# The first tap of a depthwise convolution, moved from ScalarE to VectorE

## What was changed

VectorE makes the first tap with its bias as a `tensor_scalar` out of PSUM, and then the other three taps as before. ScalarE's `act_tap` and its semaphore go; `v_cv` now counts 4 operations a piece in place of 3.

```diff
-        def act_tap(e, h, i):
-            f0 = fpair("xa", h, i)
-            e.wait_ge(p_xa, 3 * h + i + 1)
-            if h >= 1 and i == 0:
-                e.wait_ge(v_w, 2 * h)
-            e.activation(out=xc[:, 770 * i:770 * i + 770].rearrange("p (b n) -> p b n", n=385),
-                         in_=pslice(f0, 1024).rearrange("p (b n) -> p b n", n=512)[:, :, 1:386], func=AF.Identity,
-                         scale=par[:, P_CW + h * 4 + 1:P_CW + h * 4 + 2], bias=par[:, P_CB + h:P_CB + h + 1]).then_inc(a_tap)
...
         def dve_conv(e, h, i):
             xcp = xc[:, 770 * i:770 * i + 770].rearrange("p (b n) -> p b n", n=385)
             src = pslice(fpair("xa", h, i), 1024).rearrange("p (b n) -> p b n", n=512)
-            e.wait_ge(a_tap, 3 * h + i + 1)
+            e.wait_ge(p_xa, 3 * h + i + 1)
+            if h >= 1 and i == 0:
+                e.wait_ge(v_w, 2 * h)
+            e.tensor_scalar(out=xcp, in0=src[:, :, 1:386], scalar1=par[:, P_CW + h * 4 + 1:P_CW + h * 4 + 2],
+                            scalar2=par[:, P_CB + h:P_CB + h + 1], op0=ALU.mult, op1=ALU.add).then_inc(v_cv)
             for j, tp in enumerate((0, 2, 3)):
-                if j > 0:
-                    e.wait_ge(v_cv, 9 * h + 3 * i + j)
+                e.wait_ge(v_cv, 12 * h + 4 * i + j + 1)
                 e.scalar_tensor_tensor(out=xcp, in0=src[:, :, tp:tp + 385], scalar=par[:, P_CW + h * 4 + tp:P_CW + h * 4 + tp + 1], in1=xcp,
                                        op0=ALU.mult, op1=ALU.add).then_inc(v_cv)
```

More of the change, by code:

```diff
@@ L136, in build_nc @@
             "g_idz", "g_ident", "g_ones", "g_negh", "g_pad", "g_rstd", "g_vrs", "g_ors")]
-        a_cs, a_e1, a_sp, a_ssq, a_xm, a_gv, a_tap, a_u, a_gb, a_ga, a_gate, a_a, a_a2, a_sq, a_osq = [sem(n) for n in (
-            "a_cs", "a_e1", "a_sp", "a_ssq", "a_xm", "a_gv", "a_tap", "a_u", "a_gb", "a_ga", "a_gate", "a_a", "a_a2", "a_sq", "a_osq")]
+        a_cs, a_e1, a_sp, a_ssq, a_xm, a_gv, a_u, a_gb, a_ga, a_gate, a_a, a_a2, a_sq, a_osq = [sem(n) for n in (
+            "a_cs", "a_e1", "a_sp", "a_ssq", "a_xm", "a_gv", "a_u", "a_gb", "a_ga", "a_gate", "a_a", "a_a2", "a_sq", "a_osq")]
         v_cst, v_csb, v_mod, v_gm, v_ms, v_xs, v_xm, v_gx, v_bt, v_bst, v_mv, v_ve, v_vh = [sem(n) for n in (
@@ L166, in freed_by @@
         def freed_by(kind, h, i):
-            return {"v": (a_gv, h + 1), "bt": (v_bt, 8), "gx": (v_gx, 1), "xa": (v_cv, 9 * h + 3 * i + 3), "u": (a_u, 2 * h + i + 1),
+            return {"v": (a_gv, h + 1), "bt": (v_bt, 8), "gx": (v_gx, 1), "xa": (v_cv, 12 * h + 4 * i + 4), "u": (a_u, 2 * h + i + 1),
                     "gb": (a_gb, 2 * h + i + 1), "ga": (a_ga, 2 * h + i + 1), "mix": (v_fin, 2 * h + i + 1)}[kind]
@@ L407, in act_program @@
                     act_v(e, 2 * g - 3)
[L408 to L412, removed]
                 if g <= 6:
@@ L420, in act_program @@
             act_v(e, 15)
-            act_tap(e, 0, 2)
             act_u(e, 0, 0)
@@ L446, in act_program @@
                 act_a2(e, h, 0)
-                if h < 7:
-                    act_tap(e, h + 1, 0)
                 act_a(e, h, 1)
-                if h < 7:
-                    act_tap(e, h + 1, 1)
                 act_a2(e, h, 1)
-                if h < 7:
-                    act_tap(e, h + 1, 2)
                 act_root(e, h, 0)
@@ L473, in dve_cast @@
         def dve_cast(e, h):
-            e.wait_ge(v_cv, 9 * h + 9)
+            e.wait_ge(v_cv, 12 * h + 12)
             if h >= 1:
@@ L481, in dve_w @@
             e.wait_ge(a_gate, 12 * (s // 2) + 9 + 3 * (s % 2))
-            e.wait_ge(v_cv, 9 * (s // 2) + 9)
+            e.wait_ge(v_cv, 12 * (s // 2) + 12)
             e.scalar_tensor_tensor(out=ti[:, 0:NV], in0=ti[:, 0:NV], scalar=1.0, in1=xc[:, 0:NV], op0=ALU.add, op1=ALU.mult).then_inc(v_w)
```

## The computation

```python
def short_conv(xa, w, b):
    L = xa.shape[1]
    xp = jnp.pad(xa, ((0, 0), (CONV_PAD_LEFT, CONV_WIDTH - 1 - CONV_PAD_LEFT), (0, 0)))
    y = xp[:, 0:L] * w[0]
    for k in range(1, CONV_WIDTH):
        y = y + xp[:, k:k + L] * w[k]
    return y + b

def rglru_direction(xc, h0, wa, ba, wx, bx, lam, reverse):
    ...
    r = jax.nn.sigmoid(jnp.einsum('blhi,hij->blhj', xh, wa) + ba).reshape(Bn, L, LRU_WIDTH)
    i = jax.nn.sigmoid(jnp.einsum('blhi,hij->blhj', xh, wx) + bx).reshape(Bn, L, LRU_WIDTH)
    log_a = -LRU_C * r * jax.nn.softplus(-lam.astype(jnp.float32))
    a = jnp.exp(log_a)
    u = jnp.sqrt(-jnp.expm1(2.0 * log_a)) * (i * xc)
    a_cum, h = lax.associative_scan(_lin_combine, (a, u), reverse=reverse, axis=1)
```

## Baseline

| | before |
|---|---|
| time, median of 3 runs | 719.03 us (718.96 to 719.38) |
| time of the profiled execution | 719.03 us |
| span of its slowest core (core 3) | 717.5 us |
| spans of the 8 cores | 711.8 to 717.5 us |
| mean granted TensorE clock, by core | 0.895 to 0.907 |
| busy: PE / VectorE (DVE) / ScalarE (ACT) / GpSimd (POOL) | 71% / 66% / 53% / 10% |

### Its profile

How to read it: one execution, slowest core, us unless ns; L and a number is a source line. 1 busy time by engine, 2 the same in 40 slices (tenths; PEclk the granted TensorE clock), 3 DMA queues, 4 the chain that set the end, 5 groups by cost and what they waited for, 6 DMA issues and landing times.

```text
span 717.5 us, 7493 instructions; the slowest of 8 cores (711.8 to 717.5 us)
## 1 busy us (share of the span) xinstructions
PE 510.9 (71%) x2498; PEld 244.1 (34%) x2498; DVE 472.6 (66%) x449; ACT 380.5 (53%) x380; POOL 72.1 (10%) x108
## 2 busy tenths in 40 slices
PE   1133999999767767767767767767768109999994
PEld 1122555544333333333333333333333003444441
DVE  1114799744239948958957957957957995277554
ACT  2214756326478478478488487587587840022111
POOL 3002322210000000000000000000000000011000
PEclk9999999999889989989988988988988757999998
DMA  8999943033213213213222322321100993066422
GB/s 171 181 206 254 213 94 30 0 28 32 22 16 30 22 16 29 23 15 28 24 44 22 31 44 19 34 45 15 16 29 3 157 231 108 1 217 223 166 102 115
DMA packets 54150, 54.83 MB, mean 76 GB/s; under 512 B 40032, under 2 KB 40032, under 8 KB 54112
## 3 DMA queue, kind: packets, MB, share of 16 engines
q0 software_dynamic: 43888, 22.29, 26.8%
q1 hardware_dynamic: 10224, 32.06, 13.0%
HBM read 66.14 MB, written 10.49 MB: 107 GB/s over the span
## 4 chain that ended last, share of the span: by engine, by line
PE 62%; DVE 12%; ACT 8%; issue 8%; DMA 7%; another core or an unknown queue 2%; DVEq 0%; POOL 0%; SPq 0%; ACTq 0%; POOLq 0%
PE ps L727 22%; PE ps L769 16%; PE ps L717 10%; PE ps L707 7%; DVE xc L470 7%; DMA adaW<-ada_w 6%; PE ps L759 5%; ACT tr L351 2%; ACT xc L307 2%; PE ps L782 2%; DMA ti<-yspill 2%; DVE xcb L477 1%; ACT L323 1%; ACT gub L323 1%
## 5 line engine op out<-in xcount | busy, mean ns | idle before, releaser
L727 PE MATMUL ps<-xmT,wr 128*128 128x512 bf16 x768 | 189.3, 405 | 29.8 <-ACT gub L323 28.4
L470 DVE SCALAR_TENSOR_TENSOR xc<-ps,par,xc 128x770 f32<-128x770 f32 x72 | 72.7, 1019 | 89.5 <-ACT xc L307 84.1
L727 PEld LDWEIGHTS ps<-xmT,wr 128*128 128x128 bf16 x768 | 78.5, 103 | 137.1 <-issue 60.4
L717 PE MATMUL ps<-xmT,wr 128*128 128x388 bf16 x384 | 80.2, 374 | 45.2 <-DVE xc L470 45.2
L769 PE MATMUL ps<-xmT,V 128*128 128x512 bf16 x256 | 62.2, 387 | 30.2 <-DMA ti<-yspill 30.0
L759 PE MATMUL ps<-xcb,wg 128*128 128x512 bf16 (+1 forms) x160 | 46.3, 399 | 36.6 <-DVE xcb L477 21.1
L717 PEld LDWEIGHTS ps<-xmT,wr 128*128 128x128 bf16 x384 | 41.5, 109 | 83.3 <-issue 63.2
L225 POOL DMA_DIRECT2D wr<-w_in x32 | 28.2, 881 | 326.0 <-PE ps L727 220.7
L351 ACT ACTIVATE ti<-ps,der 128x1024 f32<-128x1024 f32 (+1 forms) x48 | 41.2, 899 | 36.6 <-PE ps L759 36.3
L707 PE MATMUL ps<-W,xmT 128*128 128x512 bf16 x256 | 57.8, 384 | 1.1 <-DVE Bt L577 0.7
L351 ACT ACTIVATE tr<-ps,der 128x1024 f32<-128x1024 f32 (+1 forms) x48 | 40.7, 907 | 13.6 <-PE ps L759 13.5
(11 more groups left out here) (94 smaller groups left out, 674.9 us busy)
## 6 DMA issues: line engine op xcount, KB each, us to landing
xin<-x SPq DMA_DIRECT2D x16, 512.0 KB, 11.3
wr<-w_in POOLq DMA_DIRECT2D x32, 256.0 KB, 5.5
out<-tr SPq DMA_DIRECT2D x16, 512.0 KB, 2.9
adaW<-ada_w POOLq DMA_DIRECT2D x3, 2048.0 KB, 34.1
xmT<-w_out POOLq DMA_DIRECT2D x2, 2048.0 KB, 26.0
gub<-x SPq DMA_DIRECT2D x8, 512.0 KB, 4.0
a<-x SPq DMA_DIRECT2D x8, 512.0 KB, 4.3
W<-w_in POOLq DMA_DIRECT2D x1, 2048.0 KB, 60.8
```

The costliest lines, as they stand in the source:

```text
L470: e.scalar_tensor_tensor(out=xcp, in0=src[:, :, tp:tp + 385], scalar=par[:, P_CW + h * 4 + tp:P_CW + h * 4 + tp + 1], in1=xcp, op0=ALU.mul ...
L717: m = e.matmul(pslice(c + b * 512, 388), lhsT=wr[:, k * 128:(k + 1) * 128], rhs=xmT[:, k * XP + o:k * XP + o + 388], start=(k == 0), stop= ...
L727: m = e.matmul(pslice(c + b * 512, 512), lhsT=wr[:, slot * 1024 + k * 128:slot * 1024 + (k + 1) * 128], rhs=xmT[:, k * XP + o:k * XP + o + ...
```

## Expected

In the heads no engine was taken as full; VectorE idled for ScalarE's first tap. 719 us less 33.5 us over seven heads plus 1.5 us in the opening stage gave 687 us, range 679 to 697.

## On the chip

New time over old: 0.9535, so faster.

| | before | after |
|---|---|---|
| time, median of 5 runs | 718.96 us (717.2 to 719.38) | 685.21 us (684.03 to 686.04, and 696.57) |
| ratio to before | | 0.9535, 95% interval 0.9514 to 0.9556 |
| span of core 3 | 717.5 us | 680.5 us |
| granted TensorE clock of core 3, mean | 0.903 | 0.927 |
| period of a head, core 3: cast to cast, mean of the five steps from head 1 to head 6 | 54.6 us | 49.4 us |

The kernel is 4.65% faster, 33.4 us of 718.96. The profiled execution of after took 696.57 us, with a lower granted clock on cores 6 and 7 (at most 0.902, spans over 694 us, against 678.5 to 682.0 us on the other six cores), so it is left out of the ratio, and what is read from its trace is of core 3, the core of the rows before, or a mean of cores 0 to 3.

A forecast was written before the change was run, and what follows sets the result against it.

The forecast's parts named there:

- What bounds the heads: In the heads, no engine is full; VectorE idles for ScalarE's first tap, 84.1 us of such waits over the run.
- the strongest case for the other side: VectorE itself limits the heads, so 24 added passes of 1.12 us cost 27 us: 746 us; slower was given 0.04.
- The size per head: From the first conv-input matmul to the cast, 4.5 us less a head, or 5.0 us; seven heads give 32 to 35 us.
- The open point: Third pair's conv-input matmuls in a head: 4.84 us again, or 2.7 us if the shorter pause lets TensorE run faster.
- ScalarE would not hold it back: ScalarE, rid of three taps of 0.98 us and a wait, reaches its roots and next gates some 6 us earlier.
- The opening stage: Before the heads' steady run, head 0's three taps join VectorE's queue: 1.5 us added, 3.3 us at most.

## Afterwards

### Why the prediction was right

The main cause: VectorE's convolution waited for ScalarE's first tap, which stood behind two Exp passes in ScalarE's in-order program although its input had been in PSUM for some 4.5 us. With only that late start put back into the changed kernel (waits alone, the tap still on VectorE) the time was 729.55 us, where the kernel before took 722.94 us on the same chip, and the period of a head, from the cast of its convolution to the next head's, went from 49.4 back to 54.6 us.

- **What bounds the heads: right.** The prediction said that no engine was full and that VectorE idled for the tap. The 84.1 us of waits for ScalarE went to none, and 24.8 us of waits for the matmuls came instead. VectorE got 24 more passes of 1.07 us and the kernel was faster all the same, so the strongest case for the other side (746 us, VectorE the limit) did not occur. In the Trainium skill, the page "Perfetto Trace Analysis", section "Optimizing Scalar/DVE Operations", says that moving work from VectorE to ScalarE may make sense if VectorE is saturated. That condition did not hold here: VectorE was busy for 66% of the span, and with work given back to it the kernel was 4.65% faster.
- **The size per head: right where it was placed.** The prediction put 4.5 to 5.0 us into the stretch from a head's first conv-input matmul to its cast. That stretch went from 21.4 to 16.7 us, by 4.8 us (mean of heads 1 to 6, cores 0 to 3). A piece of four passes took 355.31 - 350.92 = 4.4 us, where 4.5 had been assumed. The open point, whether the third pair of conv matmuls takes 4.84 or 2.7 us, came out as both in turn: 4.46 and 2.79 us in every other head. The period fell by a little more, 54.6 to 49.4 us; some 0.3 to 0.4 us a head lie behind the cast, which the sum did not have. The seven heads together gave 34.9 us (cores 0 to 3), the upper end of 32 to 35.
- **ScalarE would not hold it back: right, with little to spare.** The prediction had ScalarE at its roots some 6 us earlier; they start 5.8 us earlier (19.1 to 13.3 us after the head's first conv-input matmul), and the first gate then waits for VectorE, 5.7 us over seven heads on core 3. With passes of the tap's size put back on ScalarE at the old places, and VectorE untouched, a head took 50.0 us in place of 49.4, and ScalarE was the later one. With the taps left on ScalarE but moved forward among the Exp passes, the kernel took 0.9656 of the time before: most of the gain comes with ScalarE's load unchanged, though its third tap no longer waits for matmuls there either.
- **The opening stage: mis-sized.** The prediction took 1.5 us, at most 3.3 us, for head 0's taps in VectorE's queue. The cast of head 0 came 2.8 us later (149.0 to 151.8 us, mean of cores 0 to 3). With head 0's taps left on ScalarE it came at 149.3 us, and the kernel took 0.9508 of the time before in place of 0.9535. That difference is within the uncertainty, so it isn't shown that these 2.8 us cost time.
- **Not in the sum: the part behind the last cast**, 1.9 us shorter in the mean of cores 0 to 3 (3.6 us on core 3, 1.1 us on core 0). This was read from the traces and not tried.

In the mean of cores 0 to 3 the parts add up to the change of the span: +2.8 us to the first cast, -34.9 us over the seven heads, -1.9 us behind them, together -34.0 us (714.6 to 680.6). The prediction had +1.5 and -33.5 us, and 687 us in all; the time is 685.21 us. That it came this close is in part luck: the gain of the heads and the opening cost were both taken 1.3 to 1.4 us too small, which cancels, and what remains is about the size of the part behind the last cast.

### What to carry to other kernels

When an engine idles for another, look at what stood ahead of the releasing instruction in that engine's program, not only at how long the instruction takes: a pass of 0.98 us cost 5 us a head here because of its place. Moving it to the waiting engine, even the busier one, removes both the place and the hand-over; reordering alone already gave 3.4% here. Then test the other engine's way too, since a gain on one way ends where the next one binds: after the change ScalarE's first gate waited only some 0.8 us a head for VectorE (5.7 us over seven heads), and with its three passes put back ScalarE was the later one. Check as well whether the late start lengthens the other way: here ScalarE itself waited some 3.3 us a head for matmuls that VectorE had held up.

### What the runs showed of the hardware

The third pair's 16 matmuls ran at two speeds behind the same pause. PE on core 3 in single stretches; the columns are the window, its length, busy us of PE and of weight loads with counts, granted clock, DMA share, GB/s. The kernel before, first and second pair and then the third:

```profile
361.49:366.92 5.43, 5.43 (x32) 3.02 (x31) 1.00 0.57 120
373.39:378.23 4.84, 4.84 (x16) 2.11 (x16) 0.57 0.01 3
```

The kernel after, two heads one behind the other:

```profile
299.39:304.82 5.43, 5.42 (x32) 3.02 (x31) 1.00 0.50 48
307.10:309.89 2.79, 2.79 (x16) 1.46 (x16) 1.00 0.00 0
347.94:353.37 5.43, 5.43 (x32) 3.02 (x31) 1.00 0.62 127
355.65:360.11 4.46, 4.46 (x16) 1.98 (x16) 0.62 0.00 0
```

And the third pairs of heads 1 to 7 on PE's timeline after:

```profile
208.14 2.79 PE L699 MATMUL ps<-xmT,wr 128*128 128x388 bf16 x16 [2.27 <-DVE xc L452]
...
257.02 4.47 PE L699 MATMUL ps<-xmT,wr 128*128 128x388 bf16 x16 [2.62 <-DVE xc L452]
...
307.10 2.79 PE L699 MATMUL ps<-xmT,wr 128*128 128x388 bf16 x16 [2.27 <-DVE xc L452]
...
355.65 4.46 PE L699 MATMUL ps<-xmT,wr 128*128 128x388 bf16 x16 [2.27 <-DVE xc L452]
...
405.88 2.79 PE L699 MATMUL ps<-xmT,wr 128*128 128x388 bf16 x16 [2.27 <-DVE xc L452]
...
454.46 4.45 PE L699 MATMUL ps<-xmT,wr 128*128 128x388 bf16 x16 [2.27 <-DVE xc L452]
...
504.76 2.80 PE L699 MATMUL ps<-xmT,wr 128*128 128x388 bf16 x16 [2.36 <-DVE xc L452]
```

Before, behind 6.46 us of idle time, the third pair was granted 0.57 of the full clock, mostly the 1.2 GHz level, and took 4.8 us in every head. After, behind 2.27 us, it was granted the full 2.4 GHz in one head and 0.62 in the next, so that it took 2.79 or 4.46 us. The length of the pause alone doesn't decide it; what does was not tried. Nor is the strict alternation a rule: with head 0's taps left on ScalarE, core 0 had two slow third pairs one behind the other (4.36 and 4.47 us).

VectorE's `tensor_scalar` out of PSUM took 1074 ns for 770 f32 elements, no less than its `scalar_tensor_tensor` (1020 ns) and about 0.09 us more than ScalarE's tap (984 ns). In the Trainium skill, the page "VectorE: DVE Perf Modes", section "Why PSUM operands drop a tier", says that an f32 operand in PSUM keeps VectorE at its base rate. The trace fits that: the 1074 ns are 1.39 ns an element, where the cast, another operation, took 1365 ns for 2307 f32 elements out of SBUF, 0.59 ns an element. No run here made the tap from SBUF.
